# Both score halves of an attention unit side by side in four PSUM banks, and two banks left for the other tiles

## What was changed

The two halves of a unit's scores get banks 0 and 1, and banks 2 and 3. They are issued together, right behind the weighing of the unit before; the exponential of half 0 comes ahead of the inverse of the unit before, that of half 1 behind it, and both products with the bias table follow. The events of a unit become one instead of two. All other tiles go round banks 4 and 5 while attention lasts.

```diff
--- before.py
+++ after.py
@@ -223,15 +223,21 @@
 
     units = [(t, l, n) for t in (a, b) for n in range(len(TL[t].units(l)))]
 
-    def score(u, kb):
-        return [("sc",) + u + (kb,), ("ex",) + u + (kb,), ("pr",) + u + (kb,)]
-
-    events = [score(units[0], 0), score(units[0], 1)]
+    def scores(u):
+        return [("sc",) + u + (0,), ("sc",) + u + (1,)]
+
+    def probabilities(u):
+        return [("pr",) + u + (0,), ("pr",) + u + (1,)]
+
+    first = units[0]
+    events = [scores(first) + [("ex",) + first + (0,), ("ex",) + first + (1,)] + probabilities(first)]
     for i, u in enumerate(units):
-        more = i + 1 < len(units)
-        events.append(score(units[i + 1], 0) if more else [])
-
-        events.append([("wd",) + u] + (score(units[i + 1], 1)[:1] if more else []) + [("fd",) + u] + (score(units[i + 1], 1)[1:] if more else []) + [("fo",) + u])
+
+        if i + 1 < len(units):
+            n = units[i + 1]
+            events.append([("wd",) + u] + scores(n) + [("ex",) + n + (0,), ("fd",) + u, ("ex",) + n + (1,)] + probabilities(n) + [("fo",) + u])
+        else:
+            events.append([("wd",) + u, ("fd",) + u, ("fo",) + u])
     return events
 
 
@@ -545,7 +551,7 @@
         def next_bank():
 
             ring["dense"] += 1
-            return 2 + ring["dense"] % 4 if held["attention"] else ring["dense"] % 6
+            return 4 + ring["dense"] % 2 if held["attention"] else ring["dense"] % 6
 
         def claim(b):
             if b in emptied:
@@ -742,8 +748,8 @@
             qv = big[g.side][:, 24 + 4 * quad:28 + 4 * quad, j * 128:(j + 1) * 128]
             if first_unit[g.group, l] == (t, l, n):
                 held["attention"] = True
-            claim(0)
-            claim(1)
+            claim(2 * kb)
+            claim(2 * kb + 1)
             pe.wait_ge(a_evac, "q", t, l, 4 * quad + 3)
             pe.wait_ge(a_evac, "k", t, l, 0)
             if g.side == 0 and j == 0 and g.group > 0:
@@ -753,13 +759,13 @@
                 for sq in range(NSEQ):
                     for gq in range(2):
                         p0, p1 = gq * 64, (gq + 1) * 64
-                        ins = mm(bank(gq)[:, sq * 32:(sq + 1) * 32], kcT[p0:p1, sq, :], qv[p0:p1, :, sq * 8:sq * 8 + 8], True, True, skip_group_check=True)
+                        ins = mm(bank(2 * kb + gq)[:, sq * 32:(sq + 1) * 32], kcT[p0:p1, sq, :], qv[p0:p1, :, sq * 8:sq * 8 + 8], True, True, skip_group_check=True)
             else:
                 for gq in range(2):
                     p0, p1 = gq * 64, (gq + 1) * 64
-                    ins = mm(bank(gq), kT[p0:p1, l, g.slot + j - 1 + kb, :], qv[p0:p1], True, True)
+                    ins = mm(bank(2 * kb + gq), kT[p0:p1, l, g.slot + j - 1 + kb, :], qv[p0:p1], True, True)
             ps_full.done(ins, ("sc", t, l, n, kb))
-            emptied[0] = emptied[1] = (a_att, ("ex", t, l, n, kb))
+            emptied[2 * kb] = emptied[2 * kb + 1] = (a_att, ("ex", t, l, n, kb))
 
         def weigh(t, l, n):
             g = TL[t]
@@ -932,7 +938,7 @@
                 act.wait_ge(v_att, "pr", *exp_user[kb])
             exp_user[kb] = (t, l, n, kb)
             act.wait_ge(ps_full, "sc", t, l, n, kb)
-            a_att.done(e.activation(out=expS[:, kb, :], in_=pall[:, 0:1024], func=AF.Exp), ("ex", t, l, n, kb))
+            a_att.done(e.activation(out=expS[:, kb, :], in_=pall[:, kb * 1024:(kb + 1) * 1024], func=AF.Exp), ("ex", t, l, n, kb))
 
         def inverse(t, l, n):
             rv = rD[:, unit_index[t, l, n] % 2]
```

## The computation

```python
proj = jnp.einsum('bld,de->ble', h, w_in)
b_g, c_g, xc, q, k, v, gates = jnp.split(proj, SPLITS, axis=-1)
conv_out, conv_tail = short_conv(c_g * xc, conv_prefix, conv_w)
y_conv = jnp.einsum('blc,cd->bld', b_g * conv_out, w_br_conv)
# window_attention: a block of 128 queries sees its own block of keys and the one before
s = jnp.einsum('nqkgd,nskd->nkgqs', qg, k) * (HEAD_DIM ** -0.5)
s = jnp.where(mask, s + bias, NEG_INF)
p = softmax(concatenate([s, sink]))[..., :-1]
o = jnp.einsum('nkgqs,nskd->nqkgd', p, v)
y_attn = jnp.einsum('bla,ad->bld', o, w_br_attn)
mixed = jnp.einsum('bld,de->ble', sigmoid(g_conv) * y_conv + sigmoid(g_attn) * y_attn, w_o)
```

## Baseline

| what | before |
|---|---|
| time, median (range) of 3 runs | 2470.52 us (2470.15 to 2877.16) |
| profiled execution: its time / its span | 2470.36 us / 2468.7 us |
| busy: TensorE (PE), VectorE (DVE), ScalarE (ACT) | 97%, 41%, 41% of the span |
| granted TensorE clock of the 8 cores | 0.993 to 0.997 of full speed |
| chain of work that ended last | PE 88%, DVE 4%, issue 3%, ACT 2%, DMA 2% |
| exponentials of scores (L935), 128x1024 | 140, 1016 ns each |
| first step of a unit's inverse (L940), 128x512 | 70, 632 ns each |
| score times bias table (L1003, att from att, Etab) | 144, 1193 ns each |
| ScalarE emptying a bank (L861) / VectorE emptying a bank (L1003, big from pall, big) | 482 ns / 543 ns each |

### Profiler output for the unedited kernel

How to read it: one execution, slowest core, us unless ns; L and a number is a source line. 1 busy time by engine, 2 the same in 40 slices (tenths; PEclk the granted TensorE clock), 3 DMA queues, 4 the chain that set the end, 5 groups by cost and what they waited for, 6 DMA issues and landing times.

```text
span 2468.7 us, 44755 instructions; the slowest of 8 cores (2462.5 to 2468.7 us)
## 1 busy us (share of the span) xinstructions
PE 2392.6 (97%) x16704; PEld 1444.1 (58%) x16704; DVE 1019.6 (41%) x1975; ACT 1002.2 (41%) x1811; POOL 247.0 (10%) x470
## 2 busy tenths in 40 slices
PE   5899999999999999999999999999999999999997
PEld 4555566665667655556665556665565666555564
DVE  1256441335551436551145654043647215464512
ACT  2543442344452444453245353244435324444421
POOL 1111111111111010011010000100000101000000
PEclk9999999999999999999999999999999999999999
DMA  9775789986768854467555465775455755635561
GB/s 190 123 125 91 122 136 151 156 142 112 131 111 137 204 95 77 81 120 119 100 92 104 80 116 102 120 183 103 82 90 83 120 100 90 111 66 93 83 109 59
DMA packets 75646, 278.41 MB, mean 113 GB/s; under 512 B 8688, under 2 KB 9840, under 8 KB 75376
## 3 DMA queue, kind: packets, MB, share of 16 engines
q0 software_dynamic: 67104, 244.35, 60.4%
q1 hardware_dynamic: 8336, 31.21, 3.8%
HBM read 509.60 MB, written 14.17 MB: 212 GB/s over the span
## 4 chain that ended last, share of the span: by engine, by line
PE 88%; DVE 4%; issue 3%; ACT 2%; DMA 2%; DVEq 0%; POOL 0%; ACTq 0%; POOLq 0%
PE pall L555 88%; DMA wslot<-w_in 2%; DVE att L1003 1%; DVE hu L1003 1%; DVE big L1003 1%; DVE hu L1037 1%; DVE xT L1003 0%; ACT L877 0%; ACT big L919 0%; ACT L919 0%; ACT att L935 0%; ACT big L861 0%; ACT att L940 0%; ACT rstd L877 0%; DVEq L96 0%
## 5 line engine op out<-in xcount | busy, mean ns | idle before, releaser
L555 PE MATMUL pall<-hu,wslot 128*128 128x384 bf16 (+2 forms) x7776 | 1282.5, 323 | 15.4 <-DMA wslot<-w_in 12.5
L555 PEld LDWEIGHTS pall<-hu,wslot 128*128 128x128 bf16 x7776 | 752.6, 98 | 498.4 <-issue 47.8
L555 PE MATMUL pall<-big,wslot 128*128 128x384 bf16 (+3 forms) x5512 | 897.4, 318 | 16.9 <-DVE big L1003 14.1
L555 PEld LDWEIGHTS pall<-big,wslot 128*128 128x128 bf16 x5512 | 526.0, 98 | 347.3 <-issue 29.4
L1003 DVE TENSOR_TENSOR big<-big 128x384 bf16<-128x384 bf16 (+2 forms) x481 | 166.8, 354 | 325.7 <-ACT big L921 314.1
L921 ACT ACTIVATE big<-pall 128x384 bf16<-128x384 f32 (+1 forms) x384 | 177.9, 483 | 244.1 <-PE pall L555 242.0
L1003 DVE TENSOR_TENSOR att<-att,Etab 128x1024 bf16<-128x1024 f32 (+1 forms) x144 | 171.4, 1193 | 183.2 <-ACT att L935 183.1
L1003 DVE TENSOR_TENSOR big<-pall,big 128x384 bf16<-128x384 f32 (+1 forms) x288 | 151.8, 543 | 159.7 <-PE pall L555 125.0
L888 ACT ACTIVATE sqr<-pall 128x384 bf16<-128x384 f32 (+1 forms) x96 | 46.4, 483 | 378.3 <-PE pall L555 378.3
L1003 DVE TENSOR_TENSOR hu<-hu,rstd 128x768 f32<-128x768 f32 (+1 forms) x96 | 89.4, 931 | 237.5 <-ACT rstd L879 237.5
L1296 POOL DMA_DIRECT2D wslot<-w_ff x192 | 101.6, 530 | 846.8 <-PE pall L555 846.5
(11 more groups left out here) (90 smaller groups left out, 1074.6 us busy)
## 6 DMA issues: line engine op xcount, KB each, us to landing
wslot<-w_ff POOLq DMA_DIRECT2D x192, 512.0 KB, 10.0
wslot<-w_in POOLq DMA_DIRECT2D x150, 512.0 KB, 10.7
wslot<-w_ada POOLq DMA_DIRECT2D x48, 512.0 KB, 11.7
wslot<-w_brc POOLq DMA_DIRECT2D x24, 512.0 KB, 7.2
wslot<-w_bra POOLq DMA_DIRECT2D x24, 512.0 KB, 6.7
wslot<-w_o POOLq DMA_DIRECT2D x24, 512.0 KB, 6.4
xT<-xin SPq DMA_DIRECT2D x12, 768.0 KB, 12.3
yout<-xT SPq DMA_DIRECT2D x24, 384.0 KB, 9.9
```

The lines of the kernel that those rows point to most:

```text
L555: return pe.e.matmul(out, lhsT=lhsT, rhs=rhs, start=start, stop=stop, **kw)
```

## Timing with the edit

New time over old: 1.0907, so slower.

The change makes the kernel slower: 1.0907 times the time before, 95% interval [1.0883, 1.0931]. Undisturbed runs take 2693.98 and 2698.20 us, against 2469.76 to 2470.52 us before; the median of all four runs, 2834.35 us, holds two runs in each of which one die (half of the cores) was held at a lower clock, so the ratio is the number to use. The profiled execution took 2693.98 us; its slowest core spans 2692.4 us.

What follows compares the result with a forecast made beforehand. TensorE, busy for 2392.6 of 2468.7 us, was taken to bound the kernel. Waits of 161 and 25 us, less 7 for the switch and 10 already there, gave +169 us, rounded to 2640 us, range 2570 to 2710.

Steps and rivals of the forecast that it cites:

- A unit makes TensorE wait 1.1 to 2.5 us, over 3 us at convolution tiles: Per attention unit, the third dense tile waits for the first's bank; taken as 2.3 us, 161 us for 70 units.
- The place of each step: From the start of weighing, the third tile wants its bank at 4.1 us; ScalarE frees it near 5.2, VectorE 6.6.
- Beside attention, two banks cost some 25 us: Alternating bg and conv tiles leave 0.49 us to empty a bank taking about 0.75; with paired brc tiles, some 25 us.
- All waits together: TensorE's added waits: 161 us at the units plus some 25 us beside attention, less some 10 us already there.
- Scores side by side save 7 us: Two score matmul pairs side by side on TensorE save perhaps 0.1 us at one switch, about 7 us over 70 units.
- Nothing was counted for the matmuls themselves: TensorE's busy time, 2392.6 us before, was changed in the sum only by the 7 us saved at the switch.
- The danger named for the forecast: Exponentials start earlier than counted and evictions land between them, mostly hiding TensorE's waits: 2463 us; chance of within 2% 0.05.

## Looking back

### Why the prediction was right, and its sum too small

The main cause of the slowdown is the ring of two PSUM banks for all tiles beside attention, made worse by the order in which ScalarE and VectorE come to empty them. With the order of the change but four banks in the ring the kernel took 1.006 times the time before, with three 1.039, with two (the change) 1.091. (The banks were freed by leaving out half of the score matmuls; the others hold TensorE just as long, 41.5 us against 41.7, and the exponentials keep their size.) With two banks put into the old order, that of the kernel before, it took 1.067. With two banks and the change's order on TensorE, but ScalarE and VectorE allowed to empty a bank ahead of the second exponential and of the products, it took 1.031. The two causes do not add up: the ring in the old order costs 6.7%, the order with four banks 0.6%, both together 9.1%.

The prediction forecast 2640 us, in a range of 2570 to 2710, slower with a chance of 0.93. It took 2694 and 2698 us: the direction and the mechanism were right, and the loss of 224 us was under-sized at 169. That the time stayed inside the range is in part luck: with waits as large as forecast it would have come out near its upper end, for a cost of some 73 us had no term in the sum. The terms, one by one:

- *A unit makes TensorE wait 1.1 to 2.5 us, over 3 us at convolution tiles.* This held. The trace shows 2.30 us where VectorE empties the bank, 0.88 us where ScalarE does, with a second wait of 0.55 us behind it, and 3.11 us at convolution tiles (timeline of TensorE in the changed kernel):

```profile
990.07 1.46 PE L561 MATMUL pall<-hu,wslot 128*128 128x384 bf16 x8 [0.88 <-ACT sqr L867]
992.09 4.06 PE L561 MATMUL pall<-hu,wslot 128*128 128x384 bf16 x24 [0.55 <-DVE hu L1009]
...
1036.71 0.65 PE L561 MATMUL pall<-hu,diag 128*128 128x384 bf16 x3 [3.11 <-DVE big L1009]
```

Over the whole trace the waits for evictions that end within 7 us of the start of a unit's scores come to 161 us, those within 12 us to 175 us: 2.3 to 2.5 us for each of 70 units, where 2.3 was forecast. The place of each step was right too: counted from the start of weighing, the prediction had TensorE stop at 4.1 us and the bank free near 6.6; in the unit where TensorE stood still for 2.30 us the trace has 4.29 (972.63 to 976.92) and 6.45 (the eviction ended at 979.08).
- *Beside attention, two banks cost some 25 us where bg and conv tiles alternate and where paired brc tiles claim both banks at once.* Such waits are there: 0.24 us at a bg tile, 0.65 and 0.99 us about a pair. By the count above, 15 to 29 us of waits lie outside the units, where the kernel before had 12, so 3 to 17 us were added, less than forecast; where a unit's waits end is a matter of the count.
- *All waits together, 161 + 25 less 10 that were there already: 176 us.* TensorE's idle time grew by 159.9 us (236.0 instead of 76.1). This was slightly too much.
- *Scores side by side save 7 us.* They save more, 11.6 us of busy time: all score matmuls were busy for 53.3 us before and 41.7 after, as these rows of matmuls by shape show, first before, then after (busy us, mean ns | idle):

```profile
L555 PE MATMUL pall<-big,kT 64*128 64x512 bf16 x272 | 53.3, 388 | 2.7 <-DVE hu L1003 2.7
```

```profile
L561 PE MATMUL pall<-big,kT 64*128 64x512 bf16 x272 | 41.7, 381 | 1.9 <-ACT sqr L867 1.5 <-DVE hu L1009 0.4
```

- *Nothing was counted for the matmuls themselves.* This is the step that failed: the sum kept TensorE's work at its old pace and added only waits. TensorE's busy time grew by 63.8 us with the same 16704 matmuls, and with the 11.6 saved, 75.4 us have to be explained. Most of it is the clock. These rows give busy time in stretches of 5 us of the changed kernel (us, then busy time and instructions of PE, PEld, DVE, ACT, POOL, then the granted clock, the DMA share and GB/s):

```profile
970.00:975.00 5.00, 5.00 (x35) 2.41 (x34) 1.25 (x2) 1.88 (x3) 0.00 (x0) 1.00 0.00 0
975.00:980.00 5.00, 2.70 (x17) 1.47 (x16) 3.51 (x4) 2.57 (x5) 0.00 (x0) 1.00 0.00 0
980.00:985.00 5.00, 5.00 (x23) 2.37 (x22) 0.56 (x1) 0.49 (x1) 0.00 (x0) 0.66 0.01 3
...
1010.00:1015.00 5.00, 2.70 (x18) 1.50 (x17) 2.85 (x4) 1.00 (x2) 0.47 (x2) 1.00 0.68 105
1015.00:1020.00 5.00, 5.00 (x34) 2.45 (x33) 1.25 (x2) 1.66 (x3) 0.61 (x2) 1.00 0.61 103
```

After the 2.30 us stall that ends at 979.22 the clock falls to its lower level of 1.2 GHz for part of the next stretch (mean 0.66): TensorE is busy throughout and gets 23 matmuls done, where 5 us hold some 31 of this shape at the pace of a long run (0.162 us each). The weight loads, one for each matmul, show the fall directly, as they come 0.32 us apart:

```profile
980.62 0.15 PEld L561 LDWEIGHTS pall<-hu,wslot 128*128 128x128 bf16 x1 [0.16 <-issue]
980.94 0.15 PEld L561 LDWEIGHTS pall<-hu,wslot 128*128 128x128 bf16 x1 [0.17 <-issue]
981.26 0.15 PEld L561 LDWEIGHTS pall<-hu,wslot 128*128 128x128 bf16 x1 [0.17 <-issue]
```

After an equal stall that ends at 1012.56 the clock does not fall. Summed over all stretches of 5 us from 50 us on, busy time times (1 - granted clock) is 59.5 us in the changed kernel and 5.2 us before: by this estimate the clock cost 54 us. The rest is about what the profile books at each stop: a run of 16 matmuls that a wait follows counts 2.77 us, where 16 at the pace of a long run are 2.60, and there are some 113 more waits for evictions; 113 times 0.17 us is an estimate of 19 us, and no run tested it by itself. So 160 + 54 + 19 - 12 = 221 us, against the 223.7 by which the span grew. The same reckoning can be tried on the kernel of the old order with two banks: 29 us for the clock and 104 more waits for evictions give 47 us, and its busy time grew by 49.1.

The clock follows the stalls, not the clump of score and weighing matmuls. With the same clump and four banks the eight cores were granted 0.990 to 0.997, close to before; with the same clump, two banks and evictions let in between, 0.993 to 0.996. In that last run TensorE waited for evictions about as many times as in the change (132 and 143) but for 98 us in sum instead of 190, and hardly any clock was lost (the same sum gives 9.1 us). The Trainium skill, in "TensorE: Matmul & The Clock Gate", section "A second HAM failure mode: psum-queue depth-cycling", says of another kernel that frequent short idles of TensorE between groups of matmuls, from cycling through PSUM banks, made its clock go back and forth between the two levels. The trace agrees in kind, with a mean of 0.66 in the stretch above beside 1.00 in its neighbours; but 132 shorter waits, in the run with evictions let in between, cost hardly any clock.

The danger named for the forecast, that evictions would land between the exponentials so that the waits are hidden, did not come about, since each engine kept to the plan's order: the bank above was emptied only behind both exponentials and both products. It was the right place to look: when the plan let evictions in between, two thirds of the loss went (1.031 times the time before instead of 1.091).

### What to carry to other kernels

Count the depth of a PSUM ring against the longest line that an eviction can stand in on its in-order engine, not against the engine's mean load: here ScalarE and VectorE were busy for under 40% of the time, and TensorE still stopped with every unit. Where banks have to be given away, move the long steps behind the next evictions in the issue order in the same stroke. And when a change adds stalls to a TensorE that was full, charge them twice: the idle time, and the lower clock and the stops themselves behind it, here by estimate 73 us on top of 160. The Trainium skill, in "Perfetto Trace Analysis", section "Optimization Strategy", says that one and the same gap, recurring through a stretch on the engine that should be full, can mean too little SBUF or PSUM for the next tile. The trace agrees: the 2.3 us stall returned in the changed kernel, was at most 1.1 us at xc evictions with three banks, and was gone between cg and xc tiles with four.

### What the runs showed of the hardware that was not expected

- A stall of 2.3 us, coming back about every 10 us, took the clock down after some of the stalls and not after others; which of them was not settled. On the whole the lower clock cost the changed kernel some 54 us of busy time, by the estimate above, and the kernel with as many but shorter waits (132 instead of 143, 98 us instead of 190) some 4 us.
- A score half of one matmul on 64 rows takes TensorE as long as one of two matmuls on the two halves of the rows: 41.5 us for 136 matmuls of 64x512, against 41.7 us for 272; in both timelines the two halves of a unit take 0.54 us from their start to the next tile (949.56 to 950.10, 973.61 to 974.15). The pair runs side by side.
